# Moving two-row modulation sums from TensorE to VectorE in an eight-core layer kernel

## The edit

Chunks with two rows are no longer multiplied on TensorE. `ada_sum` now serves both kinds: for a two-row chunk VectorE reads each block twice, once for each accumulator, and the two accumulators take turns. They lie in columns 4096 to 4608 of each half of z, so the last chunk of z is kept only once they have been read there, and two temporaries move. `ada_turn` adds over the partitions once for each row, `ada_dve` turns once for each row, and `ada_pe` and `ada_act` go. The chunks have new slots: in each layer two-row chunks are the second, fourth, sixth and eighth, where they were the fifth to the eighth.

```diff
@@ -109,22 +109,29 @@
 SLOTS = len(LAYER_PIECES)
 OUT_SLOT, GATE_SLOT = PIECES * N_IN, PIECES * N_IN + len(OUT_PIECES)
 
-ADA_SLOTS = ((4, 6, 7, 8), (10, 11, 12, 13), (15, 16, 17, 18), (20, 21, 23, 24), (30, 31, 32, 33), (35, 36, 37, 38), (40, 41, 42, 43), (45, 46, 47, 48),
-             (50, 52, 54, 56), (67, 68, 70, 71), (74, 75, 77, 78), (80, 81, 82, 83))
-ADA_TURN = (9, 14, 19, 28, 34, 39, 44, 49, 57, 72, 79, 84)
+ADA_SLOTS = ((4, 6, 8, 9), (5, 7, 10, 12), (13, 14, 16, 17), (18, 20, 22, 24), (21, 23, 25, 26), (29, 31, 37, 39), (38, 40, 41, 43), (42, 44, 45, 47),
+             (49, 50, 52, 54), (59, 61, 63, 65), (68, 70, 72, 73), (76, 78, 80, 82))
+ADA_TURN = (11, 15, 19, 28, 31, 41, 45, 49, 57, 67, 75, 84)
+ADA_BOTH = (1, 3, 5, 7)
+INDEX_SLOT, LAST_HEADS_SLOT, MIXED_SLOT = 21, 50, 55
+ADA_BY_INDEX, ADA_BY_HEADS, ADA_BY_MIXED = (sum(turn < slot for turn in ADA_TURN) for slot in (INDEX_SLOT, LAST_HEADS_SLOT, MIXED_SLOT))
 ADA_LAYER = len(ADA_SLOTS)
 ADA_L = DEPTH * ADA_LAYER
 
 
 def ada_both(a):
 
-    return 4 <= a % ADA_LAYER < 8
+    return a % ADA_LAYER in ADA_BOTH
+
+
+def ada_like(a):
+
+    return [m for m in range(a) if ada_both(m) == ada_both(a)]
 
 
 def ada_chunk(a):
 
-    l, n = a // ADA_LAYER, a % ADA_LAYER
-    return 4 * l + n - 4 if ada_both(a) else 8 + 8 * l + (n if n < 4 else n - 4)
+    return len(ada_like(a)) if ada_both(a) else 2 * PIECES + len(ada_like(a))
 
 
 RAW, HIGH = 10, 6
@@ -169,12 +176,8 @@
                 for part, slot in enumerate(slots):
                     for half in range(2) if slot == q else ():
                         a = l * ADA_LAYER + n
-                        if ada_both(a):
-                            n_pe += 1
-                            done[a_at[a, part, half]] = ("pe", n_pe)
-                        else:
-                            n_dve += 1
-                            done[a_at[a, part, half]] = ("dve", n_dve)
+                        n_dve += 1
+                        done[a_at[a, part, half]] = ("dve", n_dve)
     assert len(done) == len(halves)
     return halves, w_at, a_at, [done[i] for i in range(len(halves))], n_split
 
@@ -242,6 +245,7 @@
         W0 = KT * TOK
         wtail = wsmall[:, 0:256].rearrange("p (l k n) -> p l k n", l=DEPTH, k=KT)
         mod_rows = wsmall[:, 256:768]
+        both_rows = [z[:, s * ZW + 4096:s * ZW + 4608] for s in range(NT)]
         wgates = wsmall[:, 256:512].rearrange("p (k n) -> p k n", k=KT)
         zt = z[:, :].rearrange("p (t n) -> p t n", t=NT)
         part_rows = [wsmall[:, c0:c0 + P] for c0 in (0, 128, 512, 640)]
@@ -344,39 +348,34 @@
                 dve.wait_ge(half_high, key_split(m, j) + i + 1)
                 dve.tensor_tensor(ring_r[:, PAIR[b], half], ring[:, PAIR[b], half], high[:, PAIR[b], half], ALU.subtract).then_inc(half_low, 1)
 
-        def ada_pe(pe, a, j):
-
-            if a >= 1 and j == 0:
-                pe.wait_ge(ada_rows, a)
-                pe.wait_ge(ada_done, a)
-            for q in range(PIECE_KT):
-                i = A_AT[a, j, q // 2]
-                if q % 2 == 0:
-                    pe.wait_ge(raw_full[i % RAW // 2], 16 * (i // RAW + 1))
-                k = PIECE_KT * j + q
-                mm = pe.matmul(ps[32 * q:32 * q + 2, 7, :], cols[:, C_SILU + 2 * k:C_SILU + 2 * k + 2],
-                               pool_f[:, i % RAW, q % 2 * CHUNK:(q % 2 + 1) * CHUNK], start=(j == 0), stop=(j == 3), tile_position=(0, 32 * q))
-                if q % 2:
-                    mm.then_inc(half_done["pe"], 1)
-
         def ada_sum(dve, a, j):
 
-            if j == 0 and a >= 1:
-                dve.wait_ge(ada_turned, a)
+            if j == 0 and ada_like(a):
+                dve.wait_ge(ada_turned, ada_like(a)[-1] + 1)
+            sums = both_rows if ada_both(a) else [mod_rows]
+            written = [None] * len(sums)
             for q in range(PIECE_KT):
                 i = A_AT[a, j, q // 2]
                 if q % 2 == 0:
                     dve.wait_ge(raw_full[i % RAW // 2], 16 * (i // RAW + 1))
-                w, by = pool_f[:, i % RAW, q % 2 * CHUNK:(q % 2 + 1) * CHUNK], col(C_SILU + 2 * (PIECE_KT * j + q))
-                if j == 0 and q == 0:
-                    s = dve.tensor_scalar(mod_rows, w, by, None, ALU.mult)
-                else:
-                    s = dve.scalar_tensor_tensor(mod_rows, w, by, mod_rows, ALU.mult, ALU.add)
-                if q % 2 == 0:
-                    chain(dve, "dve", s)
-                else:
-                    s.then_inc(half_done["dve"], 1)
-                    dve.wait_ge(half_done["dve"], RING_DONE[i][1])
+                w = pool_f[:, i % RAW, q % 2 * CHUNK:(q % 2 + 1) * CHUNK]
+                for m, rows in enumerate(sums):
+                    by = col(C_SILU + 2 * (PIECE_KT * j + q) + m)
+                    if written[m]:
+                        dve.wait_ge(*written[m])
+                    elif j:
+                        dve.wait_ge(half_done["dve"], RING_DONE[A_AT[a, j - 1, 1]][1])
+                    if j == 0 and q == 0:
+                        s = dve.tensor_scalar(rows, w, by, None, ALU.mult)
+                    else:
+                        s = dve.scalar_tensor_tensor(rows, w, by, rows, ALU.mult, ALU.add)
+                    if q % 2 and m == len(sums) - 1:
+                        s.then_inc(half_done["dve"], 1)
+                        written[m] = half_done["dve"], RING_DONE[i][1]
+                    else:
+                        n_step["dve"] += 1
+                        s.then_inc(dve_step, 1)
+                        written[m] = dve_step, n_step["dve"]
             if j == PIECES - 1:
                 dve.drain().then_inc(ada_rows, 1)
 
@@ -384,30 +383,22 @@
             pe.wait_ge(ada_rows, a + 1)
             if a >= 1:
                 pe.wait_ge(ada_done, a)
-            rows = mod_rows.rearrange("p (b g n) -> p g b n", b=4, g=GROUPS)
-            add = sel4[:, 0, :] if ada_both(a) else ones[:, 0:32]
-            for g in range(GROUPS):
-                mm = pe.matmul(ps[32 * g:32 * g + 32, 7, 0:P].rearrange("p (b n) -> p b n", b=4), add, rows[:, g], start=True, stop=True,
-                               tile_position=(0, 32 * g))
+            for m, sums in enumerate(both_rows if ada_both(a) else [mod_rows]):
+                rows = sums.rearrange("p (b g n) -> p g b n", b=4, g=GROUPS)
+                for g in range(GROUPS):
+                    mm = pe.matmul(ps[32 * g:32 * g + 32, 7, m * P:(m + 1) * P].rearrange("p (b n) -> p b n", b=4), ones[:, 0:32], rows[:, g],
+                                   start=True, stop=True, tile_position=(0, 32 * g))
             mm.then_inc(ada_turned, 1)
-
-        def ada_act(sc, a):
-            sc.wait_ge(half_done["pe"], RING_DONE[A_AT[a, 3, 1]][1])
-            if a >= 1:
-                sc.wait_ge(ada_turned, a)
-            for q in range(4):
-                c = sc.copy(mod_rows[32 * q:32 * q + 2, :], ps[32 * q:32 * q + 2, 7, :])
-            c.then_inc(ada_rows, 1)
 
         def ada_dve(dve, a):
             dve.wait_ge(ada_turned, a + 1)
             k = 4 * ada_chunk(a)
-            chain(dve, "dve", dve.transpose(turned[:, :], ps[:, 7, 0:P]))
             blocks = turned[:, :].rearrange("p (b n) -> p b n", b=4)
-            if ada_both(a):
-                c = dve.tensor_copy(adac[:, k:k + 4, :], blocks[:, :, 0:2])
-            else:
-                c = dve.tensor_copy(adac[:, k:k + 4, 0], blocks[:, :, 0])
+            for m in range(1 + ada_both(a)):
+                chain(dve, "dve", dve.transpose(turned[:, :], ps[:, 7, m * P:(m + 1) * P]))
+                c = dve.tensor_copy(adac[:, k:k + 4, m], blocks[:, :, 0])
+                if m < ada_both(a):
+                    chain(dve, "dve", c)
             c.then_inc(ada_done, 1)
 
 
@@ -1143,7 +1134,7 @@
                     def index_group(l, g):
 
                         if g == 0:
-                            pe.wait_ge(ada_done, ADA_LAYER * l + 3)
+                            pe.wait_ge(ada_done, ADA_LAYER * l + ADA_BY_INDEX)
                             pe.wait_ge(turn_read["act"], TURN_ACT(l, "ti", 2))
                             pe.wait_ge(turn_read["dve"], TURN_DVE(l, "ti", 1))
                         else:
@@ -1317,7 +1308,7 @@
                             pe.wait_ge(roped, 5 * l + 3 + 2)
                             pe.wait_ge(at_logits, HEADS * l + HEAD0["B"] + 3)
                             turn_blocks(4, [columns(QB0 + 3 * HD), columns(QB0 + 4 * HD)]).then_inc(turn_full, 1)
-                            pe.wait_ge(ada_done, ADA_LAYER * l + 8)
+                            pe.wait_ge(ada_done, ADA_LAYER * l + ADA_BY_HEADS)
                             turn_blocks(7, [columns(KB0 + 3 * HD), columns(KB0 + 4 * HD)]).then_inc(turn_full, 1)
                         attend(l, q)
                         if 21 <= q <= 26:
@@ -1412,14 +1403,10 @@
                             side(l, q)
                             for a0, slots in enumerate(ADA_SLOTS):
```

(26 more changed lines are left out.)

## What the kernel has to compute

```python
for i in range(DEPTH):                      # DEPTH = 2, x is (256, 2048), all in float32
    u = rms_norm(h, norm_g[i])
    z = u @ w_in[i]                         # 14 chunks of 512 columns, and 8 columns more
    ...                                     # three attentions, gates, w_o, w_pg
# the block behind them
sh1, sc1, gt1, sh2, sc2, gt2 = split(silu(c) @ w_ada + b_ada, 6)             # w_ada: 2048 x 12288
csh1, csc1, cgt1, csh2, csc2, cgt2 = split(silu(c_ctx) @ w_ada + b_ada, 6)
... = split_in(modulate(x, norm1_g, sh1, sc1) @ w_in_2)
... = split_in(modulate(ctx, norm1_g, csh1, csc1) @ w_in_2)
```

## Where the time went without the edit

| | |
|---|---|
| time, median of 3 runs (lowest to highest) | 1910.12 us (1908.91 to 1912.54) |
| profiled execution, its own time | 1902.08 us |
| span of its slowest core | 1900.2 us |
| busy over the span: TensorE | 1689.9 us (89%) |
| VectorE | 1125.4 us (59%) |
| ScalarE | 699.3 us (37%) |
| from 0 to 700 us: TensorE, VectorE busy | 680.76 us, 481.24 us |
| from 700 to 1000 us: TensorE, VectorE busy | 298.47 us, 207.78 us |
| granted TensorE clock from 0 to 1400 us | 1.00 of full speed |

### Profiler output for the unedited kernel

One profiled execution on the slowest core, in us unless ns is written; L12 is line 12 of the kernel. 1 busy time (PEld: TensorE's weight loads), 2 busy tenths in 40 slices (PEclk: granted clock), 3 DMA queues, 4 the chain that ended last, 5 costly groups with the idle time before them and its releaser, 6 DMA issues.

```text
span 1900.2 us, 23808 instructions; the slowest of 8 cores (1894.4 to 1900.2 us)
## 1 busy us (share of the span) xinstructions
PE 1689.9 (89%) x9289; PEld 1195.7 (63%) x9289; DVE 1125.4 (59%) x2058; ACT 699.3 (37%) x1142; POOL 114.6 (6%) x141
## 2 busy tenths in 40 slices
PE   6999999999999999999999999999999956655444
PEld 5777777778877877777777887775785531121111
DVE  5686676576667667667658677973246520055333
ACT  5434445365344533453536544642232110011001
POOL 1000000000000000000000100000100010035220
PEclk9999999999999999999999999999999976566655
DMA  7966466766697796657677889768899999999997
GB/s 221 325 246 238 174 246 219 270 247 228 234 313 258 246 323 226 244 178 241 227 263 244 248 291 312 257 212 290 294 305 308 336 332 342 339 305 340 333 341 267
DMA packets 74400, 515.87 MB, mean 271 GB/s; under 512 B 8512, under 2 KB 8672, under 8 KB 14128
## 3 DMA queue, kind: packets, MB, share of 16 engines
q1 hardware_dynamic: 58976, 421.88, 64.1%
q0 software_dynamic: 15312, 92.46, 15.1%
HBM read 511.95 MB, written 2.36 MB: 271 GB/s over the span
## 4 chain that ended last, share of the span: by engine, by line
PE 73%; DMA 19%; DVE 5%; issue 2%; ACT 1%; POOL 0%; SPq 0%; POOLq 0%; ACTq 0%; DVEq 0%
PE ps L1392 16%; PE ps L1397 16%; PE ps L1393 15%; DMA pool<-in_stream_dram 10%; DMA pool<-in_up_dram,z 8%; PE ps L1489 3%; PE ps L1676 2%; PE ps L313 2%; PE ps L357 2%; PE ps L315 1%; PE ps L314 1%; PE ps L1134 1%; DVE wsmall L374 1%; PE ps L1272 1%; DVE pool_r L2364 1%
## 5 line engine op out<-in xcount | busy, mean ns | idle before, releaser
L2364 DVE TENSOR_TENSOR pool_r<-pool,pool_r 128x1024 fp32r<-128x1024 f32 x352 | 414.1, 1219 | 138.8 <-ACT pool_r L1875 135.9
L1875 ACT CAST pool_r<-pool 128x1024 fp32r<-128x1024 f32 x352 | 351.4, 1051 | 262.7 <-DMA pool<-in_stream_dram 240.1
L1392 PE MATMUL ps<-pool_r,h_r 128*128 128x512 f32 x1024 | 415.2, 406 | 6.1 <-ACT pool_r L1875 5.2
L1393 PE MATMUL ps<-pool_r,act_r 128*128 128x512 f32 x960 | 376.0, 392 | 0.0
L1397 PE MATMUL ps<-pool_r,h_r 128*128 128x512 f32 x1024 | 275.8, 391 | 2.3 <-DVE pool_r L2364 2.2
L1392 PEld LDWEIGHTS ps<-pool_r,h_r 128*128 128x128 f32 x1024 | 193.0, 189 | 84.0 <-issue 34.5
L1397 PEld LDWEIGHTS ps<-pool_r,h_r 128*128 128x128 f32 x1024 | 192.6, 188 | 44.8 <-DVE pool_r L2364 3.6
L1393 PEld LDWEIGHTS ps<-pool_r,act_r 128*128 128x128 f32 x960 | 181.1, 189 | 36.5 <-issue 0.7
L374 DVE SCALAR_TENSOR_TENSOR wsmall<-pool,cols,wsmall 128x512 f32<-128x512 f32 x240 | 180.1, 751 | 15.4 <-DMA pool<-in_stream_dram 8.5
L1489 PE MATMUL ps<-pool,z 128*32 128x512 f32 x632 | 106.1, 770 | 40.9 <-DMA pool<-in_stream_dram 37.9
L1393 PE MATMUL ps<-pool_r,z_r 128*128 128x512 f32 x352 | 139.3, 396 | 0.0
(11 more groups left out here) (534 smaller groups left out, 2351.9 us busy)
## 6 DMA issues: line engine op xcount, KB each, us to landing
pool<-in_stream_dram SPq DMA_DIRECT2D x373, 1024.0 KB, 7.7
z<-in_stream_dram SPq DMA_DIRECT2D x21, 1024.0 KB, 11.6
act<-in_stream_dram SPq DMA_DIRECT2D x6, 1024.0 KB, 14.0
r<-in_w_ple_dram POOLq DMA_DIRECT2D x8, 512.0 KB, 9.9
act<-in_w_uq_dram POOLq DMA_DIRECT2D x6, 576.0 KB, 9.8
act<-in_w_ukv_dram POOLq DMA_DIRECT2D x4, 768.0 KB, 11.7
act<-in_x_dram SPq DMA_DIRECT2D x4, 512.0 KB, 7.2
act<-in_x_dram POOLq DMA_DIRECT2D x4, 512.0 KB, 7.2
```

Source lines behind the costliest of these rows:

```text
L1392: pe.matmul(ps[:, 2 * par + s, :], x_high, high_, start=(k == 0), stop=False)
L1393: pe.matmul(ps[:, 2 * par + s, :], x_low, high_, start=False, stop=False)
L1875: sc.copy(pool_r[:, RAW + w % HIGH, :], pool_f[:, i % RAW, :]).then_inc(half_high, 1)
L2364: dve.tensor_tensor(pool_r[:, i % RAW, :], pool_f[:, i % RAW, :], pool_r[:, RAW + w % HIGH, :], ALU.subtract).then_inc(half_low, 1)
```

## Forecast, written ahead of the run

The prediction took TensorE to bound the kernel, with VectorE becoming the pace at the new sums. Savings in places and 6 to 20 us lost in each layer summed to some +12 us: 1922 us, 8 times in 10 between 1890 and 1948.

## On the chip

The kernel now needs 2.5% more time.

The changed kernel is slower. The ratio of its time to that of before is 1.0252, 95% interval 1.0174 to 1.033: four runs of 1951.01 to 1976.78 us against 1908.91 to 1912.91 us.

The account below looks back on a forecast made before the run.

Parts of the forecast that it names:

- TensorE sets the pace, and some 29 us leave it: TensorE, busy for all but 1.5 of 300 us, loses 33.3 us of two-row products and regains some 4 us.
- 192 us of sums move to VectorE, and it becomes the pace where they lie densest: Slots 5 to 47: 96 us more VectorE work a layer; from 300 to 380 us, 104 us in 90.
- 6 to 20 us a layer: Loss against before in each layer, mostly at slots 37 to 47, after TensorE's old time is saved in places.
- The price of 751 ns for each of the 256 new sums: VectorE's added operations for eight chunks, 16 blocks and two accumulators: 256 at 751 ns, 192 us.
- mostly at slots 37 to 47: Main place of the forecast loss: 48 us of new sums and none of the old in each layer.
- The sum: Whole kernel: savings in places and 6 to 20 us lost in each layer, together some +12 us.
- The other side: VectorE's idle time is nearly all slack, most of 29 us stay, about 1888 us; faster by over 0.2%: chance 0.32.

## Review

### Why the prediction was wrong

The main cause of the loss is VectorE's time for the two-row sums. With the same slots and instructions, but 15 of 16 blocks of these sums cut to 32 of 512 columns (narrow sums), the kernel took 1896.23 us, a ratio of 0.9925 to the kernel before; with full sums the ratio is 1.0252. The new slots are the second cause: giving the first and last three chunks of each layer their old places brought the ratio from 0.9925 to 0.9794 with narrow sums, and from 1.0252 to 1.0192 with full ones. (The intervals of the last two overlap; in the profiles, the last of the 176 slots came 24.9 us earlier with narrow sums and 10.9 us earlier with full ones.) In what follows a stretch is timed from the last products of its first slot to those of its last, as the median of the eight cores.

- **TensorE sets the pace, and some 29 us leave it: right, and a little small.** With its two-row products narrowed in the kernel before, and nothing else changed, the stretch from slot 28 to 51 fell from 168.7 to 155.9 us in each layer. With them gone, and narrow sums on VectorE, it took 152.2 us, 33 us less over both layers.
- **192 us of sums move to VectorE, and it becomes the pace where they lie densest: right.** Its work in that stretch of the first layer rose from 116.0 to 171.4 us on core 6 (about 40 us of two-row sums, and 15 us of one-row sums that the new slots moved there), and the stretch from 168.7 to 178.0 us. With half of the new sums it took 161.4 us, with narrow ones 152.2 us. The loss of 9.3 us a layer is net: 25.8 us lost to VectorE, 16.5 us gained on TensorE. It lies inside the 6 to 20 us a layer that were forecast.
- **The price of 751 ns for each of the 256 new sums: a little too high.** Two accumulators in turn overlap, and 240 of the sums took 161.8 us, 674 ns each, some 18 us less than forecast. Alone this would have made the loss smaller than forecast, not larger.
- **The step that failed: "mostly at slots 37 to 47".** The prediction let the loss come from that one place, and added nothing for the first fifteen slots and for those behind slot 55. But slots 5 to 14 of the two layers lost 8.5 and 8.7 us and slots 58 to 68 of the second 7.8 us, together more than the 18.6 us of slots 28 to 51 in both layers, of which slots 38 to 47 are 13. In slots 58 to 68 of the second layer VectorE had 42.0 us of work in 66.8; with the last three chunks of each layer at their old places the stretch took 58.7 us, as before. In slots 5 to 14 either of two causes was enough: they took 57.9 us before, 66.1 us with the new slots and narrow sums, 66.4 us with the old slots and full sums, 66.4 us with both, and 57.2 us with neither (first layer). The profile before had shown the warning: from 59.4 to 117.8 us the DMA share was 1.00 at 334 GB/s, and TensorE was already idle for 2.2 us. With a piece of w_ada in each of the slots 4 to 10, the new slots ask for 14 pieces in the 42.5 us that these take, 345 GB/s, where the old ones asked for 12, 296 GB/s.
- **The sum.** It said +12 us, though 6 to 20 us in each of two layers centre on 26; no savings elsewhere were given a size. The measured ratio is about +48 us on 1911. The loss of slots 28 to 51 alone, 18.6 us, would have given some 1930 us, inside the range of 1890 to 1948 us. The 25 us of the three stretches that were left out put the time outside it, at 1951.01 to 1976.78 us.
- **The other side, about 1888 us if VectorE's idle time is slack:** it did not come. VectorE's idle time was not slack enough for the full sums, nor for half of them: slots 28 to 51 then took 161.4 us instead of 152.2. With narrow sums, which do nearly fit, the kernel took 1896.23 us at the new slots.

What stays open is in part how the places act. In slots 58 to 68 the load on the stream fits with the second layer losing 7.8 us and the first 0.6: by an estimate from what landed, the second, with its other loads, would have had to take in some 330 GB/s to stay at its old time, while 269 GB/s were enough for the first. TensorE waited 5.2 us there for one high part (and its clock was 0.95), and ScalarE 27.3 us for the stream from 1095 to 1170 us (11.1 us from 1065 to 1130 us before). Which of the other loads matters was not tried. In slots 5 to 14 of the first layer four of the eight cores took 67.4 to 70.4 us while only 284 to 296 GB/s landed; why their pieces came late is not known. Nor was it tried to keep the 15 us of one-row sums out of slots 28 to 51.

### What to carry to other kernels

Moving work off the engine that sets the pace pays only up to what the next engine can take in the same slots. Lay its old and new work over each stretch, not over the span: VectorE was at 59% of the span, but at 116.0 of 168.7 us here, and 55 us more had to fit into the 152 us that TensorE needed without its old products. Some 15 of the 55 us were older work that the new order moved into the full stretch. Each slot has a second budget, what it asks of the stream: where the DMA share before is 1.00 or 0.88, as in the two stretches that lost by their slots here, moving one load a few slots ahead can cost 8 us.

### What the runs showed of the hardware that had not been expected

TensorE's clock falls where it is made to wait. Before, six of eight cores had a granted clock of 1.00 throughout slots 0 to 87 of both layers; after, every core has eight to ten short falls to half of it (1.2 GHz) there, and with narrow sums three to five. Core 5 of the changed kernel, three stretches of 10 us:

```profile
60.00:70.00 10.00, 10.00 (x93) 6.70 (x92) 7.18 (x14) 2.00 (x2) 0.53 (x1) 1.00 1.00 314
70.00:80.00 10.00, 5.90 (x17) 4.39 (x16) 8.92 (x13) 4.00 (x5) 0.00 (x0) 0.70 1.00 345
80.00:90.00 10.00, 10.00 (x44) 8.22 (x43) 9.62 (x17) 4.99 (x12) 0.53 (x1) 0.96 0.81 287
```

TensorE was idle for 4.1 us of the second, and its clock there was 0.70. The Trainium skill, "TensorE: Matmul & The Clock Gate", Part 1, says that the clock is throttled by default and that activity releases it; this trace agrees. No cost of a further fall shows where VectorE set the pace: slots 28 to 51 took 178.0 us in both layers, though core 6 had three such falls in the first and two in the second.

VectorE can be used to 96% in a stretch (171.4 of 178.1 us) with its work, which depends on TensorE and ScalarE, in strict order. One that is 93% busy (142.1 of 152.3 us) held TensorE up by 1.1 us only.
